# A two-layer diffusion backbone on eight cores: full-width value products, masks loaded earlier, weight transfers in parts, normalisation in two steps

### What is the reference?

```python
for i in range(2):                       # every sub-layer: x <- LN(alpha*x + gate*sub(mod(x)))
    if i == 0:
        qp, kp, vp = qkv_project(mod(yp), w_qkv)       # kp, vp are outputs as well
        op = context_attention(qp, kp, vp, sink) @ w_o  # 256 keys, sink logit in the softmax
        qs, ks, vs = qkv_project(mod(ys), w_qkv)
        qs, ks = rope(qs), rope(ks)
        # per block of 128 queries: 3 key blocks under a band mask of +-128, and 256 context keys
        os = latent_window_attention(qs, ks, vs, cache_k, cache_v, sink) @ w_o
    else:
        # pointwise GLU, depthwise convolution of width 31, LN, swish, pointwise
        op, os = conformer_conv(mod(yp), ...), conformer_conv(mod(ys), ...)
    yp, ys = post_norm(yp, op), post_norm(ys, os)
    yp = post_norm(yp, relu(mod(yp) @ w1 + b1)**2 @ w2 + b2)
    ys = post_norm(ys, relu(mod(ys) @ w1 + b1)**2 @ w2 + b2)
```

### What does the change do?

For the sample, V is laid out in SBUF as 192 columns for two heads, with 64 columns of ones between them. One product of 128 columns for each head then gives the head's output on one half of the partitions and its sum on the other, in a bank of its own; the sink's sum and the final multiplication are two VectorE instructions of 64 partitions each, and both banks come free with the last multiplication. The prompt attention keeps its form, but its steps stand 1.1 instead of 1.25 main steps apart, and the mask load moves from the start of section C to step 39.2 of section B. Weight pieces loaded within 12 steps of the taps are issued as four transfers of two chunks. The subtraction and the multiplication of a normalisation, one step before, are two steps with 0.9 of a chunk's distance between.

```diff
@@ norm
-    plan += [(end + 3 + p * 2 * r2, ("nrm", key, p)) for p in range(4)]
+    plan += [x for p in range(4) for x in ((end + 3 + p * 2 * r2, ("nsub", key, p)), (end + 3 + p * 2 * r2 + 0.9 * r2, ("nrm", key, p)))]
@@ schedule
-    o += [("sec", "B")] + merge(main, attn(0, 1, 1.25), adas)
+    o += [("sec", "B")] + merge(main, attn(0, 1, 1.1), adas, [(39.2, ("masks",))])
+TAPS = [[n for n, x in enumerate(STEPS) if x[:2] == ("tap", s)] for s in range(2)]
+IN_PARTS = {x[1] for n, x in enumerate(STEPS) if x[0] == "load" and any(taps[0] - 12 <= n <= taps[-1] for taps in TAPS)}
...
-    VA = [view(X0 + 28672, [8, 4, 64], BF16), view(23040, [12, 4, 64], BF16)]
-    KC, VC = view(29184, [2, 256], BF16), view(30208, [2, 4, 64], BF16)
+    VA = [view(X0 + 28672, [8, 4, 64], BF16), view(23040, [12, 2, 192], BF16)]
+    KC, VC = view(X0 + 64256, [2, 256], BF16), view(32256, [2, 2, 192], BF16)
@@ pe_program, "pv"
-                    banks.fill(q, pair[0], ("po", s, u), (ao_set, (s, u)))
-                    banks.fill(q, pair[1], ("pd", s, u), (den_set, (s, u)))
+                    for half in range(2):
+                        banks.fill(q, pair[half], (("po", "pd")[half], s, u), (ao_set, (s, u)))
...
-                for half in range(2):
-                    v_ap = VC[:, e, 2 * jp + half, :] if blk == "ctx" else VA[s][:, e, 2 * jp + half, :]
-                    pe.matmul(ps[64 * half:64 * half + 64, pv_bank, 0:4 * nqw], v_ap, p_ap[:, half, :], start=i == 0, stop=i == len(keys) - 1)
-                for half in range(2):
-                    mm = pe.matmul(ps[64 * half:64 * half + 64, den_bank, 0:4 * nqw], ONES, p_ap[:, half, :], start=i == 0, stop=i == len(keys) - 1)
+                if s == 0:
...
+                else:
+                    for half in range(2):
+                        mm = pe.matmul(ps[:, pair[half], 0:4 * nqw], (VC if blk == "ctx" else VA[1])[:, e, jp, 64 * half:64 * half + 128], p_ap[:, half, :], start=first, stop=end)
@@ dve_program, "preph", "den" and "ao" of the sample
+                dve.memset(VA[1][:, :, :, 64:128], 1.0).then_inc(*const_set.on("va_ones"))
...
+                    for half, bank in enumerate(("po", "pd")):
+                        rows, sums = slice(64 * half, 64 * half + 64), slice(64 - 64 * half, 128 - 64 * half)
+                        i = dve.tensor_tensor(DEN[rows, u % 2, 0:4 * nqw].rearrange("p (g q) -> p g q", g=4), ps[sums, banks.of((bank, s, u)), 0:4 * nqw].rearrange("p (g q) -> p g q", g=4),
+                                              VEC[rows, o:o + 4].unsqueeze(2).to_broadcast([64, 4, nqw]), ALU.add)
...
+                    for half, bank in enumerate(("po", "pd")):
+                        rows = slice(64 * half, 64 * half + 64)
+                        i = dve.tensor_tensor(H[s][rows, 4 * jp:4 * jp + 4, qcol:qcol + nqw], ps[rows, banks.of((bank, s, u)), 0:4 * nqw].rearrange("p (g q) -> p g q", g=4),
+                                              DEN[rows, u % 2, 0:4 * nqw].rearrange("p (g q) -> p g q", g=4), ALU.mult)
@@ pool_program
+                if p in IN_PARTS:
+                    for c in range(0, 6, 2):
+                        pool.dma_start(out=RING[SLOT[p]][:, c:c + 2, :], in_=src[:, c:c + 2, :]).then_inc(*w_in[SLOT[p]].on((p, c), 16))
+                    pool.dma_start(out=RING[SLOT[p]][:, 6:8, :], in_=src[:, 6:8, :]).then_inc(*w_in[SLOT[p]].on(p, 16))
...
-            elif step == ("sec", "C"):
+            elif step == ("masks",):
                 q.wait_ge(pv_mm, ("pv", 0, len(KEYS[0]) - 1))
                 pool.dma_start(out=MASKS, in_=masks_d).then_inc(*mask_in.on("masks", 16))
```

More of the change, by code:

```diff
@@ L366, in build_program @@
     kctx_d = dI("kctx", [128, 2, 256])
-    vctx_d = dI("vctx", [128, 2, 4, 64])
+    vctx_d = dI("vctx", [128, 2, 2, 192])
     rope_d = dI("rope", [128, 2, 1536])
@@ L387, in build_program @@
     ONES = sb("ONES", [64], BF16)
+    ADAT = sb("ADAT", [4, 32], F32)
     RING = [sb(f"RING{i}", [8, 512], BF16) for i in range(SLOTS)]
@@ L417, in build_program @@
     DEN = view(X0 + 8192, [2, 512], F32)
-    RT = [[view(X0 + 12288 + i * 2048, [512], F32) for i in range(2)], [view(31232, [352], F32), view(X0 + 61440, [352], F32)]]
+    RT = [[view(X0 + 12288 + i * 2048, [512], F32) for i in range(2)], [view(X0 + 62848, [352], F32), view(X0 + 61440, [352], F32)]]
     HT = [view(X0 + 12288 + i * 2048, [512], F32) for i in range(3)]
@@ L427, in build_program @@
     ACC = view(X0 + 49152, [8, 512], F32)
-    ADAT = view(X0 + 63488, [4, 32], F32)
     ZB = [view(X0 + 18432 + i * 1024, [512], BF16) for i in range(4)]
@@ L503, in build_program @@
     sc_mm, exp_set, masked, pv_mm = signal("sc_mm"), signal("exp_set"), signal("masked"), signal("pv_mm")
-    den_set, den_ln, rec_set, ao_set = signal("den_set"), signal("den_ln"), signal("rec_set"), signal("ao_set")
+    den_a, den_set, den_ln, rec_set, ao_a, ao_set = signal("den_a"), signal("den_set"), signal("den_ln"), signal("rec_set"), signal("ao_a"), signal("ao_set")
     lin_mm, acc_set = signal("lin_mm"), signal("acc_set")
@@ L642, in pe_program @@
                     pair = bank("po")
-                    banks.fill(q, pair[0], ("po", s, u), (ao_set, (s, u)))
-                    banks.fill(q, pair[1], ("pd", s, u), (den_set, (s, u)))
-                pv_bank, den_bank = pair
+                    for half in range(2):
+                        banks.fill(q, pair[half], (("po", "pd")[half], s, u), (ao_set, (s, u)))
                 if s == 0:
@@ L650, in pe_program @@
                     q.wait_ge(vc_in, "vc")
+                    q.wait_ge(const_set, "va_ones")
                 if masks[i] is None:
@@ L655, in pe_program @@
                 p_ap = PT[:, SC_NO[(s, k)] % PT_SLOTS, 0:8 * nqw].rearrange("p (j n) -> p j n", j=2)
-                for half in range(2):
-                    v_ap = VC[:, e, 2 * jp + half, :] if blk == "ctx" else VA[s][:, e, 2 * jp + half, :]
-                    pe.matmul(ps[64 * half:64 * half + 64, pv_bank, 0:4 * nqw], v_ap, p_ap[:, half, :], start=i == 0, stop=i == len(keys) - 1)
-                for half in range(2):
-                    mm = pe.matmul(ps[64 * half:64 * half + 64, den_bank, 0:4 * nqw], ONES, p_ap[:, half, :], start=i == 0, stop=i == len(keys) - 1)
+                first, end = i == 0, i == len(keys) - 1
+                if s == 0:
+                    for half in range(2):
+                        pe.matmul(ps[64 * half:64 * half + 64, pair[0], 0:4 * nqw], VA[0][:, e, 2 * jp + half, :], p_ap[:, half, :], start=first, stop=end)
+                    for half in range(2):
+                        mm = pe.matmul(ps[64 * half:64 * half + 64, pair[1], 0:4 * nqw], ONES, p_ap[:, half, :], start=first, stop=end)
+                else:
+                    for half in range(2):
+                        mm = pe.matmul(ps[:, pair[half], 0:4 * nqw], (VC if blk == "ctx" else VA[1])[:, e, jp, 64 * half:64 * half + 128], p_ap[:, half, :], start=first, stop=end)
                 mm.then_inc(*pv_mm.on(step))
@@ L767, in act_program @@
                 q.wait_ge(v_mm, step)
-                act.activation(VA[s][:, blk, :, :], ps[:, banks.of(step), 0:256].rearrange("p (j d) -> p j d", j=4), AF.Copy).then_inc(*v_set.on(step))
+                if s == 0:
+                    act.activation(VA[0][:, blk, :, :], ps[:, banks.of(step), 0:256].rearrange("p (j d) -> p j d", j=4), AF.Copy).then_inc(*v_set.on(step))
+                else:
+                    va = VA[1][:, blk, :, :].rearrange("p a (b d) -> p a b d", b=3)[:, :, 0:3:2, :]
+                    act.activation(va, ps[:, banks.of(step), 0:256].rearrange("p (a b d) -> p a b d", a=2, b=2), AF.Copy).then_inc(*v_set.on(step))
             elif kind == "sc":
@@ L935, in dve_program @@
                 dve.tensor_copy(Q[0][:, m, a0:a0 + tw], ps[:, banks.of(step), 0:tw]).then_inc(*q_set.on(step))
+            elif kind == "preph":
+                q.wait_ge(prep_h, (1, "qkv", 2, 7))
+                dve.memset(VA[1][:, :, :, 64:128], 1.0).then_inc(*const_set.on("va_ones"))
             elif kind in ("rk", "rq"):
@@ L973, in dve_program @@
                     q.wait_ge(ao_set, DEN_ORDER[no - 2])
-                dve.tensor_tensor(DEN[:, u % 2, 0:4 * nqw].rearrange("p (g q) -> p g q", g=4), ps[:, banks.of(("pd", s, u)), 0:4 * nqw].rearrange("p (g q) -> p g q", g=4),
-                                  VEC[:, o:o + 4].unsqueeze(2).to_broadcast([128, 4, nqw]), ALU.add).then_inc(*den_set.on((s, u)))
+                if s == 0:
+                    dve.tensor_tensor(DEN[:, u % 2, 0:4 * nqw].rearrange("p (g q) -> p g q", g=4), ps[:, banks.of(("pd", s, u)), 0:4 * nqw].rearrange("p (g q) -> p g q", g=4),
+                                      VEC[:, o:o + 4].unsqueeze(2).to_broadcast([128, 4, nqw]), ALU.add).then_inc(*den_set.on((s, u)))
+                else:
+                    for half, bank in enumerate(("po", "pd")):
+                        rows, sums = slice(64 * half, 64 * half + 64), slice(64 - 64 * half, 128 - 64 * half)
```

(35 more changed lines are left out.)

### Where does the old version spend its time?

The page is one execution under the profiler, slowest core; times in us unless marked ns, Lnnn a source line. Parts: engine busy times, 40 slices in busy tenths (PEclk is TensorE's granted clock), DMA queues, the critical chain, the costliest instruction groups (busy, mean ns, idle before and its releaser), DMA issues.

```text
span 1639.3 us, 32728 instructions; the slowest of 8 cores (1623.5 to 1639.3 us)
## 1 busy us (share of the span) xinstructions
PE 1498.5 (91%) x12268; PEld 739.1 (45%) x12268; DVE 701.1 (43%) x1257; ACT 779.3 (48%) x1281; POOL 323.1 (20%) x389
## 2 busy tenths in 40 slices
PE   1899888899999998999988999999998999999995
PEld 0444332333335545546555545465444444344444
DVE  0246644644544854420323448521142348522227
ACT  0646347646451648025070646723334356842347
POOL 1045613100001535000101026400010115200011
PEclk9999988999999999999999999999999999999998
DMA  9977721068527339724224433325233444454402
GB/s 177 274 161 135 115 44 27 1 115 142 89 45 180 65 66 150 134 52 79 54 53 79 78 59 71 61 43 103 55 56 76 78 78 76 103 131 77 78 1 103
DMA packets 23735, 146.03 MB, mean 89 GB/s; under 512 B 2464, under 2 KB 5024, under 8 KB 8096
## 3 DMA queue, kind: packets, MB, share of 16 engines
q0 software_dynamic: 16848, 120.99, 41.0%
q1 hardware_dynamic: 6736, 22.97, 4.2%
HBM read 250.25 MB, written 10.49 MB: 159 GB/s over the span
## 4 chain that ended last, share of the span: by engine, by line
PE 73%; ACT 8%; issue 7%; DMA 6%; DVE 4%; POOL 2%; ACTq 0%; DVEq 0%; POOLq 0%; SPq 0%
PE ps L677 31%; PE ps L687 21%; PE ps L711 7%; PE ps L733 4%; DMA RING<-W 3%; ACT ps L803 2%; PE ps L701 2%; PE ps L658 2%; PE ps L633 2%; PE ps L614 1%; PE ps L660 1%; DMA ARENA<-masks 1%; PE ps L699 1%; ACT HS L752 1%; ACT HP L846 1%
## 5 line engine op out<-in xcount | busy, mean ns | idle before, releaser
L677 PE MATMUL ps<-ARENA,RING 128*128 128x512 bf16 (+2 forms) x2368 | 478.1, 355 | 9.7 <-issue 5.6
L677 PEld LDWEIGHTS ps<-ARENA,RING 128*128 128x128 bf16 x2368 | 226.9, 98 | 231.5 <-issue 29.8
L1083 POOL DMA_DIRECT2D RING<-W x111 | 61.5, 555 | 971.6 <-PE ps L677 336.3
L687 PE MATMUL ps<-HS,RING 128*128 128x352 bf16 (+1 forms) x1280 | 236.0, 340 | 8.2 <-ACT ARENA L805 7.7
L687 PE MATMUL ps<-HP,RING 128*128 128x512 bf16 x1024 | 237.0, 381 | 4.0 <-DVE ARENA L989 2.2
L803 ACT ACTIVATE ps<-ps,VEC 128x512 f32<-128x512 f32 (+1 forms) x224 | 134.5, 601 | 185.6 <-PE ps L687 183.0
L1008 DVE SCALAR_TENSOR_TENSOR ARENA<-ps,COEF,ARENA 128x352 f32<-128x352 f32 (+2 forms) x208 | 128.8, 631 | 218.8 <-PE ps L677 218.7
L1008 DVE SCALAR_TENSOR_TENSOR RP<-ps,COEF,RP 128x512 f32<-128x512 f32 x160 | 119.2, 749 | 159.3 <-PE ps L677 159.0
L687 PEld LDWEIGHTS ps<-HS,RING 128*128 128x128 bf16 x1280 | 123.4, 98 | 113.9 <-issue 15.2
L779 ACT ACTIVATE ARENA<-ps 128x1024 bf16<-128x1024 f32 (+1 forms) x132 | 119.8, 908 | 105.4 <-PE ps L633 104.9
L813 ACT ACTIVATE ARENA<-ARENA 128x512 bf16<-128x512 f32 (+2 forms) x120 | 62.4, 540 | 199.3 <-PE ps L701 151.0
(11 more groups left out here) (108 smaller groups left out, 1604.0 us busy)
## 6 DMA issues: line engine op xcount, KB each, us to landing
RING<-W POOLq DMA_DIRECT2D x111, 1024.0 KB, 9.8
ARENA<-xT SPq DMA_DIRECT2D x3, 1408.0 KB, 15.4
ARENA<-xS SPq DMA_DIRECT2D x1, 4224.0 KB, 19.5
yP<-RP SPq DMA_DIRECT2D x8, 512.0 KB, 7.8
RP<-xP SPq DMA_DIRECT2D x1, 2048.0 KB, 16.9
RP<-xP POOLq DMA_DIRECT2D x1, 2048.0 KB, 47.3
ARENA<-xH SPq DMA_DIRECT2D x1, 2048.0 KB, 24.7
yS<-ARENA SPq DMA_DIRECT2D x4, 512.0 KB, 2.7
```

What stands on the lines that cost most here:

```text
L677: i = pe.matmul(ps[:, b, 0:tw], slot[:, kc, m % 4 * 128:(m % 4 + 1) * 128], src[:, kc, c0:c0 + tw], start=kc == 0, stop=kc == 7)
L687: i = pe.matmul(ps[:, b, 0:tw], slot[:, kc, m % 4 * 128:(m % 4 + 1) * 128], H[s][:, kc, a0:a0 + tw], start=kc == 0, stop=kc == 7)
```

### How fast was the old version?

| | before |
| --- | --- |
| time, median of 3 (lowest to highest) | 1637.91 us (1635.86 to 1639.95) |
| profiled execution: its time / span of its slowest core | 1641.02 us / 1639.3 us |
| TensorE matmul busy | 1498.5 us (91%) |
| VectorE / ScalarE / GpSimd busy | 701.1 (43%) / 779.3 (48%) / 323.1 us (20%) |
| chain that ended last | PE 73%, ACT 8%, issue 7%, DMA 6%, DVE 4%, POOL 2% |
| longest single transfers on that chain | RING<-W 3%, ARENA<-masks 1% |

### What did the forecast say?

The prediction took TensorE, busy for 91% of the span, to bound the kernel. Its terms summed as 11 + 6 + 4 + 1 = 22 us less, giving 1616 us, with a range of 1601 to 1630 us.

### Faster or slower?

The kernel now needs 1.1% less time.

The kernel after takes 1620.41 us (1616.73 to 1624.98, four runs) beside 1638.93 us of the kernel before on the same chip: a ratio of 0.9891, with a 95% interval of 0.9856 to 0.9926. The profiled execution took 1617.42 us, its slowest core 1615.9 us. The ratios leave out slow runs, in which the cores of one die ran at a lower clock, and each is taken against runs of the kernel before made beside it, while the medians of times count all runs, so that the two can differ by a few tenths of a per cent.

The account below looks back on a forecast made before the run.

Parts of the forecast that it names:

- Masks loaded earlier: Start of section C: masks land before the keys are ready, ending TensorE's stop and avoiding a cold product; 11 us.
- Full products for the sample: Sample attention: two full products replace two 64-column pairs per key block; 6 us after some remaining waits.
- the 9 us that the forecast had before waits: Sample attention: 80 wide blocks times 0.11 us saved by full products, before allowing for waits.
- 0.44 us for a key block: Sample attention: two full products should take about 0.44 us, twice 0.22 us, against 0.55 us for the pairs.
- the way named in which the change could end slower: Sample attention: doubled VectorE instructions hold accumulator banks 1.4 us longer for 20 units, only masks gain; 1655 us, slower 0.05.
- Weight transfers in parts: Taps: smaller weight transfers let TensorE's own instructions through, for which it waited 11.0 us; 4 us.
- Closer prompt attention and normalisation in two steps: Prompt attention and normalisations: both only reorder work that is not short of time; 1 us together.

### Why the prediction came out nearly right in sum, and wrong in its smaller terms

The forecast was 22 us less, at 1616 us; the kernel gained 18.5 us (1638.93 to 1620.41 us). The main cause is the earlier mask load: put into the kernel before it saves 12.2 us, and taken out of the kernel after it costs 13.7. The second is the normalisation in two steps, with 5.7 and 8.0 us in the same two ways. (These are lengths from the first output product of section C to the first gate product of section D.) Four terms made up the sum of the forecast; one of them came out as forecast, and that the sum came close is partly luck. Lengths of stretches are medians of the eight cores unless one core is named.

**Masks loaded earlier, forecast 11 us: right, and the main cause.** The reason given was that the first masked block, and VectorE's queue behind it, waits for a transfer issued late, and that the product after the stop runs slowly. Put into the kernel before with nothing but the closer prompt attention, the early masks made 1625.06 us of 1638.93, a ratio of 0.9935; taken out of the kernel after alone, they made 1635.4 us. From the first output product of section C to the first gate product of section D that is 12.2 us gained (490.7 to 478.5) and 13.7 us lost again (470.3 to 484.0), in the medians of the cores. On one core the stretch of the first five output products went from 24.71 to 11.51 us and its granted clock from 0.72 to 1.00. Two details were off: two weight pieces of 1024 KB stood ahead of the masks, not one, and four rotary steps went behind them after the change, not five. On the slowest cores the transfer took 5.3 instead of 16.5 us to land once it went ahead of the two pieces.

**Full products for the sample, forecast 6 us: right that TensorE has less to do, too high in what is left of it.** With the old pairs of half-width products put back, TensorE was busy for 216.7 us from the first feed-forward product to the last score; with the full products for 209.4. Those 7.3 us are near the 9 us that the forecast had before waits. But it put them in shorter products (0.44 us for a key block), and these are hardly shorter: 0.53 us to the next scores, against 0.55 for the two pairs. What went is 0.09 us in the step from a full product to a pair (1.83 to 1.74 us for the eight products in front). The step from full products to the scores, which use 64 rows, still costs as much: eight products in front of scores take 1.83 us in both kernels, and the forecast's 0.44 us left that out. That the sizes agree is luck. The Trainium skill, "TensorEngine Tiling (Array Packing)", section "Key Properties", says that "Changing tiling mode (not just tile) drains the TensorE"; the trace agrees in that such a step costs 0.09 us more than one to another full product.

The term failed in the waits: more than half of the gain was given back, since TensorE was idle for 12.2 instead of 8.0 us. VectorE takes 688 ns for 64 partitions and 681 for 128, so that two instructions for one double its part. The longest stop, for the final multiplication that frees the accumulator banks, grew from 2.75 to 4.29 us on one core. That was the way named in which the change could end slower, by 1.4 us for each of 20 units; it came true in this one stop, by 1.5 us. With the old pairs put back, the kernel took 1622.59 us. The 2.2 us between the two times are not clear of noise; the full products are worth 2.5 us from the first output product of section C to the first gate product of section D (472.8 to 470.3), where no core with the pairs is as short as any with full products.

**Weight transfers in parts, forecast 4 us: wrong.** The step that failed is that smaller transfers let TensorE's instructions through. TensorE's idle time in the taps in which it waited for nothing that the profile shows, which the forecast took for a wait for its own instructions, was 11.0 us before, 12.7 with parts and 12.9 with whole pieces in the kernel after (slowest cores; from 7.8 to 13.1 between the cores of the kernel after); with whole pieces the kernel took 1618.28 us, not more than with parts. What makes TensorE wait there was not found.

**Closer prompt attention and normalisation in two steps, forecast 1 us for both: mis-sized.** The step that failed is that the normalisation reorders work that isn't short of time. It read the chain of waits as almost all matmuls, where the page before has 73% of them, and VectorE as an engine with time to spare. VectorE is busy for less than half of the span, but the order in its queue decides when TensorE goes on. With one step the attention's final multiplication stood behind two subtractions and two multiplications of a normalisation, with two steps behind the subtractions alone: in the kernel after, TensorE's longest stop there is 4.29 us, and with one step put back 5.50 (one core); in the kernel before it was 3.98 us, and with two steps alone 2.74. Alone in the kernel before, the two steps made 1629.43 us (ratio 0.9951); taken out of the kernel after, they made 1628.94 us, 8.5 more. About 2 us of it are in the last normalisations (365.0 to 363.1 us from the last tap to the end), the rest where normalisation runs beside products. Part of it is the clock: with one step a stop of 2.06 us for GpSimd's pair sum (the sum of two chunks, for the statistics of the normalisation) was followed by eight products at 2.55 us, with two a stop of 1.80 us by the same products at 1.36. That stop did not come from late accumulations on VectorE, which were done some 6 us earlier in both; GpSimd's instruction before the sum took 1.56 instead of 0.85 us. The closer attention had no gain of its own, since with it, but with the masks late, section C starts as in the kernel before (25.5 us for its first five output products, 24.1 before); that the masks could have gone as early without it was not tried.

The parts also lean on each other. Undone one by one they sum to 24.2 us from the first output product of section C to the first gate product (13.7 for the masks, 8.0 for the two steps, 2.5 for the full products), where the whole change gained 20.4. Without the two steps the full products brought nothing there: 478.3 us, against 478.5 with the early masks alone. The terms that were too high (6 for 2.5 us, 4 for none) and the one that was too low (1 for 6 to 8) nearly cancelled: the forecast sum was closer than its parts by luck.

### What carries over to other kernels?

A small transfer issued behind large ones can land late (16.5 us for 128 KB behind two pieces of 1024 KB, 5.3 ahead of them): look at what stands ahead of it in its queue, and move the issue to where the space comes free, ahead of large pieces that nobody waits for yet. Judge an engine by the order in its queue as well as by its busy share: one pair of normalising multiplications in front of the attention's final multiplication held TensorE 1.2 us longer, though VectorE was busy for 43% of the span. And count the instructions that a shorter product adds on other engines: halving the partitions didn't halve their time.

### What was not expected of the hardware?

Stops of nearly the same length left the clock in different states. In the sample's feed-forward TensorE stood still for 1.80 us in the kernel after and then took 1.36 us for eight products; with one-step normalisation it stood still for 2.06 us at the same place and then took 2.55 us for them (one core). Nor does the length of a stop alone decide: a stop of 2.74 to 2.78 us for the attention's final multiplication was followed by the lower level of the clock on two of eight cores in the kernel after with the pairs, and on all eight in the kernel before with two-step normalisation. From the last score to the first gate product the clock was granted at its lower level, 1.2 GHz, for 3.4 or 6.8 us of each core with one step, and on seven of eight cores not at all with two. That cost more than the stops: TensorE was busy for 187.7 instead of 184.5 us there, and idle for only 0.7 us more (medians of the cores).
